# Expert gates: the row-number subtractions and every fourth multiplication move to GpSimd

## The edit

GpSimd makes the signed distances (iota minus row number) of a whole group in one instruction of 128 x 512 elements, in three buffers; the fourth group of a turn uses the first buffer again. ScalarE takes the absolute value of a whole group in place, waits for it, and makes the Relu as before. For the fourth group of each turn ScalarE copies the bank from PSUM to `side` (in the next turn, ahead of its third group), and GpSimd multiplies that copy into `arena`; VectorE multiplies the other three groups.

```diff
+        own = step - 1
+        spare = self.hn[:, 4:8, :].rearrange("p (b c) (t k) -> p b (c t) k", b=2, k=N_KEYS)
+        distance = [spare[:, 0, :, :], spare[:, 1, :, :],
+                    self.small[:, :].rearrange("p (t k) -> p t k", k=N_KEYS)]
+        distance.append(distance[0])
+        aside = self.side[:, 0:batch * N_KEYS]
+
+        def merge_on(eng, it, b, rows):
+            part = scores[:, :, bass.ds(it * each + b * batch, batch)]
+            return eng.tensor_tensor(part, part, rows.rearrange("p (t j) -> p j t", t=batch), ALU.mult)
+
             @block.scalar
             def _(act):
-                def subtract(it, b):
-                    if later(it) or b >= 2:
-                        act.wait_ge(left.sem, it * step + left.at(b - 1))
-                    for i in range(batch):
-                        number = turned[:, 0, bass.ds(it * each + (b * batch + i), 1)]
-                        ins = nc.scalar.activation(distance[:, b % 2, i, :], iota, ACT.Abs,
-                                                   scale=-1.0, bias=number)
-                    ins.then_inc(apart.sem, 1)
...
+                def hold(it):
+                    act.wait_ge(crossed.sem, it * step + crossed.at(step))
                     if later(it):
+                        act.wait_ge(merged_pool.sem, it + merged_pool.at(0))
+                    nc.scalar.activation(aside, self.bank[own][:, :], ACT.Copy).then_inc(held.sem, 1)
 
                 def turn(it):
                     for b in range(step):
+                        if b == 2 and later(it):
+                            hold(it - 1)
+                        act.wait_ge(apart.sem, it * step + apart.at(b + 1))
+                        nc.scalar.activation(distance[b], distance[b], ACT.Abs).then_inc(far.sem, 1)
+                        act.wait_ge(far.sem, it * step + far.at(b + 1))
+                        if later(it):
+
+                            act.wait_ge(crossed.sem, it * step + crossed.at(b - step + 1))
+                        nc.scalar.activation(hot[:, 0, b, :, :], distance[b], ACT.Relu,
+                                             scale=-1.0, bias=1.0).then_inc(left.sem, 1)
                 turn(0)
...
+                hold(turns - 1)
+
+            @block.gpsimd
+            def _(pool):
+                def subtract(it, b):
+                    if later(it) and b < own:
+                        pool.wait_ge(left.sem, it * step + left.at((b or step) - step + (b > 0)))
+                    elif b == own:
+                        pool.wait_ge(left.sem, it * step + left.at(1))
+                    numbers = turned[:, 0, bass.ds(it * each + b * batch, batch)]
+                    nc.gpsimd.tensor_tensor(distance[b],
+                                            iota.unsqueeze(1).broadcast_to([P, batch, N_KEYS]),
+                                            numbers.unsqueeze(2).broadcast_to([P, batch, N_KEYS]),
+                                            ALU.subtract).then_inc(apart.sem, 1)
+
+                def merge(it):
+                    pool.wait_ge(held.sem, it + held.at(1))
+                    merge_on(nc.gpsimd, it, own, aside).then_inc(merged_pool.sem, 1)
+
                 for b in range(step):
+                    subtract(0, b)
+                with pool.Fori(1, turns) as it:
+                    for b in range(step):
+                        subtract(it, b)
+                        if b == 2:
+                            merge(it - 1)
+                merge(turns - 1)
...
+                def turn(it):
                     for b in range(step):
                         make(it, b)
+                        if b >= 2:
+                            merge(it, b - 2)
+                        elif b == 0 and later(it):
+                            merge(it - 1, 2)
+                turn(0)
+                with dve.Fori(1, turns) as it:
+                    turn(it)
+                merge(turns - 1, 2)
+                dve.wait_ge(merged_pool.sem, merged_pool.at(turns))
...
-                    if later(it):
-                        pe.wait_ge(merged.sem, it * step + merged.at(b - step + 1))
+                    if later(it) and b < own:
+                        pe.wait_ge(merged.sem, it * own + merged.at(b - own + 1))
+                    elif later(it):
+                        pe.wait_ge(held.sem, it + held.at(0))
```

More of the change, by code:

```diff
@@ L1808, in _ @@
                 ins.then_inc(spun.up(), 1)
-        apart, left, right, crossed, merged = (
+        apart, left, right, crossed, merged, merged_pool, far, held = (
             self.counter(s) for s in ("numbers_apart", "left_made", "right_made", "rows_crossed",
-                                     "merged"))
+                                     "merged", "merged_pool", "numbers_positive", "rows_held"))
         scores = self.arena[:, 0:N_KEYS * T].rearrange("p (j t) -> p j t", t=T)
@@ L1821, in expert_weights @@
         later = lambda it: not isinstance(it, int) or it > 0
-        distance = self.hn[:, 4:8, :].rearrange("p (b c) (t k) -> p b (c t) k", b=2, k=N_KEYS)
+        own = step - 1
[7 more added lines that the diff above has]
+            return eng.tensor_tensor(part, part, rows.rearrange("p (t j) -> p j t", t=batch), ALU.mult)
         with nc.Block(no_gpsimd_drain=True) as block:
@@ L1835, in make @@
-                def make(it, b):
-                    act.wait_ge(apart.sem, it * step + apart.at(b + 1))
+                def hold(it):
+                    act.wait_ge(crossed.sem, it * step + crossed.at(step))
                     if later(it):
-                        act.wait_ge(crossed.sem, it * step + crossed.at(b - step + 1))
-                    nc.scalar.activation(hot[:, 0, b, :, :], distance[:, b % 2, :, :], ACT.Relu,
-                                         scale=-1.0, bias=1.0).then_inc(left.sem, 1)
+                        act.wait_ge(merged_pool.sem, it + merged_pool.at(0))
+                    nc.scalar.activation(aside, self.bank[own][:, :], ACT.Copy).then_inc(held.sem, 1)
@@ L1843, in turn @@
                 def turn(it):
                     for b in range(step):
-                        subtract(it, b + 1)
-                        make(it, b)
-                subtract(0, 0)
+                        if b == 2 and later(it):
[3 more added lines that the diff above has]
+                        act.wait_ge(far.sem, it * step + far.at(b + 1))
@@ L1848, in _ @@
+                        if later(it):
+                            act.wait_ge(crossed.sem, it * step + crossed.at(b - step + 1))
+                        nc.scalar.activation(hot[:, 0, b, :, :], distance[b], ACT.Relu,
+                                             scale=-1.0, bias=1.0).then_inc(left.sem, 1)
                 turn(0)
-                with act.Fori(1, turns - 1) as it:
+                with act.Fori(1, turns) as it:
                     turn(it)
-                for b in range(step):
-                    if b < step - 1:
-                        subtract(turns - 1, b + 1)
-                    make(turns - 1, b)
+                hold(turns - 1)
@@ L1870, in merge @@
                     dve.wait_ge(crossed.sem, it * step + crossed.at(b + 1))
[L1871 to L1879, removed]
+                    merge_on(nc.vector, it, b, self.bank[b][:, :]).then_inc(merged.sem, 1)
+                def turn(it):
                     for b in range(step):
                         make(it, b)
-                        merge(it, b - 2)
-                for b in range(2):
-                    merge(turns - 1, step - 2 + b)
+                        if b >= 2:
[7 more added lines that the diff above has]
+                dve.wait_ge(merged_pool.sem, merged_pool.at(turns))
             @block.tensor
@@ L1902, in _ @@
                         cross(it, b)
-        for s in (apart, left, right, crossed, merged):
+        merged.total += own * turns
+        merged_pool.total += turns
+        held.total += turns
+        for s in (apart, left, far, right, crossed):
             s.total += T // batch
```

## What the kernel has to compute

```python
def peer_ffn(h, w_q, sub_keys, u, v):
    ...
    best_s, pos = lax.top_k(cand_s, PEER_TOPK)
    best_i = jnp.take_along_axis(cand_i, pos, axis=-1)
    g = jax.nn.softmax(best_s, axis=-1)
    idx = best_i.reshape(n, PEER_HEADS * PEER_TOPK)
    g = g.reshape(n, PEER_HEADS * PEER_TOPK)
    ...
    def chunk(args):
        hc, ic, gc = args
        a = jnp.einsum('cd,ced->ce', hc, u[ic])
        a = jax.nn.gelu(a, approximate=False) * gc.astype(hc.dtype)
        return jnp.einsum('ce,ced->cd', a, v[ic])
```

## Where the time went without the edit

| | us |
|---|---|
| median of 3 runs | 2240.7 (2236.73 to 2250.08) |
| the profiled execution, its own time | 2233.21 |
| its span in the profile | 2231.4 |
| busy: TensorE / VectorE / ScalarE / GpSimd | 1969.9 / 1496.5 / 1223.9 / 15.3 |
| TensorE busy on the crossings (512 matmuls) | 81.8 |

### Its profile

How to read it: one execution, slowest core, us unless ns; L and a number is a source line. 1 busy time by engine, 2 the same in 40 slices (tenths; PEclk the granted TensorE clock), 3 DMA queues, 4 the chain that set the end, 5 groups by cost and what they waited for, 6 DMA issues and landing times. The chain is left out here.

```text
span 2231.4 us, 44147 instructions
## 1 busy us (share of the span) xinstructions
PE 1969.9 (88%) x15844; PEld 1898.3 (85%) x15844; DVE 1496.5 (67%) x3115; ACT 1223.9 (55%) x2423; POOL 15.3 (1%) x21
## 2 busy tenths in 40 slices
PE   6998888999999866999999896997998967899896
PEld 6887778999999755999999795997998867789896
DVE  4667555899755588666666577755776567568755
ACT  4454544777765699555555466003555543555644
POOL 0000000000000000000000000000000002000000
PEclk9999998999999989999999898977999989799998
DMA  5423333455566400555555351002565423046551
GB/s 176 149 96 104 123 104 123 143 179 178 179 197 190 140 0 0 179 189 196 190 196 190 121 172 46 1 2 81 178 191 163 149 95 114 20 156 194 166 172 65
DMA packets 96223, 295.96 MB, mean 133 GB/s; under 512 B 9315, under 2 KB 25830, under 8 KB 95974
## 3 DMA queue, kind: packets, MB, share of 16 engines
q1 hardware_dynamic: 96102, 294.35, 41.0%
HBM read 293.26 MB, written 1.05 MB: 132 GB/s over the span
## 5 line engine op out<-in xcount | busy, mean ns | idle before, releaser
L412 PE MATMUL bank<-a_high,w_high 128*128 128x256 f32 x3256 | 933.6, 287 | 119.2 <-DVE w_low L386 50.1
L386 DVE TENSOR_TENSOR w_low<-ring,w_high 128x512 fp32r<-128x512 f32 x1102 | 746.0, 688 | 410.5 <-ACT w_high L380 405.1
L380 ACT ACTIVATE w_high<-ring 128x512 fp32r<-128x512 f32 x1102 | 678.5, 628 | 440.3 <-PE bank L414 437.3
L413 PE MATMUL bank<-a_low,w_high 128*128 128x256 f32 x3256 | 917.7, 282 | 0.0
L414 PE MATMUL bank<-a_high,w_low 128*128 128x256 f32 x3256 | 917.4, 282 | 0.0
L412 PEld LDWEIGHTS bank<-a_high,w_high 128*128 128x128 f32 x3256 | 628.2, 193 | 135.6 <-issue 77.9
L413 PEld LDWEIGHTS bank<-a_low,w_high 128*128 128x128 f32 x3256 | 628.6, 193 | 0.4
L414 PEld LDWEIGHTS bank<-a_high,w_low 128*128 128x128 f32 x3256 | 628.1, 193 | 0.0
L412 PE MATMUL bank<-s_high,w_high 128*128 128x256 f32 x1024 | 282.9, 276 | 2.0 <-DVE s_low L1976 2.0
L413 PE MATMUL bank<-s_low,w_high 128*128 128x256 f32 x1024 | 282.8, 276 | 0.0
L414 PE MATMUL bank<-s_high,w_low 128*128 128x256 f32 x1024 | 282.8, 276 | 0.0
(11 more groups left out here) (328 smaller groups left out, 1950.1 us busy)
## 6 DMA issues: line engine op xcount, KB each, us to landing
ring<-in_stream SPq DMA_DIRECT2D x279, 512.0 KB, 3.5
ring<-in_peer_u SPq DMA_DIRECT2D x128, 512.0 KB, 3.5
ring<-in_peer_v SPq DMA_DIRECT2D x128, 512.0 KB, 3.4
ring<-in_stream SPq DMA_DIRECT2D x32, 256.0 KB, 3.2
x<-in_x SPq DMA_DIRECT2D x4, 256.0 KB, 4.9
arena<-in_mem SPq DMA_DIRECT2D x1, 1024.0 KB, 11.3
out<-x SPq DMA_DIRECT2D x4, 256.0 KB, 2.5
consts<-in_consts SPq DMA_DIRECT2D x1, 640.0 KB, 8.0
```

Of the source, the lines that this page charges most:

```text
L380: self.nc.scalar.activation(self.w_high[:, h % SLOTS, :], self.raw(h), ACT.Copy)\
L386: self.nc.vector.tensor_tensor(self.w_low[:, h % SLOTS, :], self.raw(h), self.w_high[:, h % SLOTS, :].bitcast(F32), ALU.subtract)\
L412: self.nc.tensor.matmul(to, lh, rh, start=start, stop=False, **more)
L413: self.nc.tensor.matmul(to, lh, rl, start=False, stop=False, **more)
```

## A guess before measuring

The prediction took a loop of waits between GpSimd and ScalarE as the bound: 9.5 us a turn, 1.9 us more, 30 us over 16 turns, plus some 2 us at the end, giving 2272 us, range 2249 to 2300 us.

## Measured

New time over old: 1.014, so slower.

The changed kernel takes 2277.9 us (median of 4 runs, 2268.7 to 2291.5) against 2240.4 us before (also 4 runs): a ratio of 1.014, with a 95% interval of 1.009 to 1.019. It is slower, by 1.4%.

What follows compares the result with a forecast made beforehand.

Steps and rivals of the forecast that it cites:

- a loop of waits between GpSimd and ScalarE: Expert-gate stretch: four GpSimd operations (5.8 us), Abs and Relu twice (2.5), copy (0.61), six hops; 9.5 us a turn.
- The prediction's way to the other side: Expert-gate stretch: a 512-element GpSimd operation takes only 0.9 us; loop 7.2 us or less, kernel about 2234 us or below.
- The end of the stage: End of the expert-gate stretch: ScalarE's copy and GpSimd's multiplication follow the last crossing, some 2 us more.

## Looking back

### Why the prediction was right, and where its mechanism was not

**Direction and size: right, the size in part by luck.** The prediction gave 2272 us, in a range of 2249 to 2300, and 86% for slower; measured were 2277.9 us. It drew a loop of waits between GpSimd and ScalarE of 9.5 us a turn. The true turn was 10.05 us and the loop by itself 8.4 us. It came near because two errors went against each other: GpSimd's instructions were taken too long, which made the loop 1.1 us too long, and the hold on VectorE, which brought the turn to 1.6 us beyond the loop, was missing.

**ScalarE as the limit before: right, if a little too full.** Its instructions were said to fill 121 of 122 us. The two sums were taken over a longer stretch and overlap in part: ScalarE was busy for 114.9 of 124.5 us, and VectorE for 109.0.

**ScalarE would no longer be the limit: right.** Some 6.1 us of ScalarE work were expected in a turn of four groups, with the pauses. It was busy for 27.7 of 50 us, 5.6 us a turn, and it waited 47.1 us for GpSimd's subtractions.

**The length of a GpSimd instruction: too long.** It took 1.45 us for each, from a 256-element instruction of 0.73 to 0.95 us elsewhere. The subtraction took 1.04 to 1.06 us, the multiplication 1.53 us. With these the loop is 3 x 1.05 + 1.53 us on GpSimd, 2.5 us for Abs and Relu twice, 0.6 us for the copy and 0.6 us of hops: 8.4 us a turn and not 9.5. Where the hold was gone and the loop left, with the column tiles' input moved to PSUM, the turn was 8.41 us. One link of it was another than in the sum: ScalarE's second Abs began 0.3 us after GpSimd's second subtraction was over (842.02 and 841.72 us there), behind the first Relu, so the path ran through the first Abs and Relu and not through the second subtraction. The prediction's way to the other side, with 0.9 us for a GpSimd instruction, adds up to 7.3 us a turn and not to "7.2 or less", which makes 2237 us and not 2234.

**The end of the stage: right.** Some 2 us more were expected behind the last crossing. From its start to what follows it took 1.4 us before (892.5 to 893.9) and 3.1 us after (933.1 to 936.2).

**The loop sets the turn: wrong, this is the step that failed.** The true turn was 10.05 us. With a fourth distance buffer, which takes away GpSimd's 23 us of waits for Relus, the kernel stayed at 2284 us. VectorE had been called close behind ScalarE, and the prediction then counted only the quarter of its multiplications that it loses: its column tiles were taken to cost what they did before. They cost twice as much, and VectorE was the limit, busy 50.00 of 50 us.

**The main cause.** GpSimd's instructions hold VectorE's column tiles, single-input instructions from SBUF to SBUF. Tiles are 128 x 128 float32; four of them take 1.11 us while GpSimd is idle and 3.31 us beside two GpSimd instructions back to back. Each of the 78 tiles that took over 450 ns ended 0.08 or 0.09 us after a GpSimd instruction. This costs VectorE 4.2 us a turn: its turn is 16 tiles (8.3 us, 4.1 without the hold) and three multiplications of 0.6 us, each from its start to the next instruction's, 10.05 us in all, against 7.65 us before. Three measurements show it:

- With iota read from PSUM by the column tiles, and all waits as in the change, no tile took over 420 ns (1686 before that), and the kernel fell from 2278 to 2258 us.
- With GpSimd running seven subtractions a turn, whose results nothing reads, beside the unchanged kernel, tiles went from a mean of 341 to 598 ns and the time to 2289 us, a ratio of 1.021 (1.016 to 1.025).
- VectorE's multiplications, which read one input from PSUM, were not held. With GpSimd running four subtractions a turn for nobody, each of the 64 multiplications ran beside one, and the longest took 689 ns, as before (mean 677, and 685 before). The tiles, which began when the subtraction was half over, took 396 ns in the mean there, and the kernel was no slower (2238.7 us).

This is what the Trainium skill states in "SBUF — State Buffer", section "Who interferes with whom": VectorE and GpSimd share one pair of SBUF ports as an exclusive lock, a `tensor_scalar` in a two-port mode is among those that need it, and the one that comes second is blocked until the other's instruction is over. The traces agree: the longest tile was 1686 ns beside GpSimd's 1.5 us multiplication, and 1217 ns where GpSimd had only subtractions of 1.04 to 1.10 us. The section's other half, that a VectorE instruction with at most one SBUF input outside those modes does not contend, agrees too, with the 677 ns of the multiplications that ran beside GpSimd's subtractions and the 405 ns of the tiles out of PSUM. That the port is what they contend for, and that the tiles out of SBUF run in a two-port mode, is the reading of the Trainium skill; the runs here show the hold and that it goes with where the input lies.

**What the 35 us of the stage are made of.** The stage took 125.4 us before and 160.8 after. It falls to 136.3 without the hold (24.5 us less), and to 116.4 without hold and shared buffer (19.9 more). The loop of waits alone costs 11 us against before. The two limits lie over each other: taking away the shared buffer first gave nothing. The 9 us that the stage then has over before do not show in the kernel's time: 2246.2 us, a ratio of 0.999 (0.996 to 1.002).

**TensorE's clock: not the cause.** The granted clock in the stage fell from 0.93 to 0.72 of 2.4 GHz between 800 and 850 us, a mix of stretches at 1.2 and 2.4 GHz; TensorE idled 59.2 us ahead of the crossings, and 44.0 before. The clock went with the turn: 0.72 at 10.05 us, 0.81 at 8.41 us without the hold, and 1.00 at 7.06 us with the shared buffer gone too. What it added to the turn was not measured by itself, but VectorE, the limit, waited for TensorE for 0.2 us in the whole stage.

### What to carry to other kernels

Work moved to GpSimd is not free for VectorE, even where the two share no data and no semaphore. Before moving it, look at what VectorE will be running at that moment: here 128 x 128 float32 instructions with a single tensor input, from SBUF to SBUF, lost up to a whole GpSimd instruction each time, while instructions that read PSUM beside at most one SBUF input went on. And when two limits lie over each other, undo each alone and both together, or the second can't be seen.

### What the runs showed of the hardware

- The cost falls almost wholly on VectorE: GpSimd's subtraction took 1058 ns in the mean and 1109 at most with iota for VectorE's tiles in SBUF, and 1039 and 1054 ns with it in PSUM. The 19 of 64 that took 1059 ns or more in the changed kernel all began while a tile was running.
- Of two instructions that begin almost together the tile is the one held, even where its record starts a little earlier: the first tile of the stage starts 0.06 us ahead of GpSimd's subtraction (775.36 and 775.42 us) and takes 1.18 us.
- How much GpSimd runs tells little by itself. Four instructions a turn (66.6 us busy in the stage) cost nothing, four elsewhere in the turn, with the fourth multiplication back on VectorE, came with 21 us more than before (2265.6 us), seven (117.5 us) with 44 us, and the change's five, at 90 us, with 38 us. The four that cost nothing began 0.1 us after VectorE's multiplication, which hid half of each.
- A `tensor_scalar` of 128 x 128 float32 takes 337 ns out of SBUF and 405 ns out of PSUM; four of them in a row 1.11 and 1.36 us.
- A GpSimd `tensor_tensor` of 128 x 512 float32 took 1.04 us with two inputs that are broadcasts, and 1.53 us with its output and one input in strided slices of four elements, and the other input transposed.
